# Token blocks turned by transposing transfers from block 3 on, value weights as fp32 by SP's queue, last residual on GpSimd

### Which function is being tuned?

```python
def hybrid_layer(x, ...):                       # x: (4, 4096, 1024) fp32
    h = rms_norm(x, g_pre)
    proj = h @ w_in                             # 1024 x 6144
    q, k, v, z_a, cb, cc, cx, z_c, ga, gc = split(proj)
    o = diff_attention(q, k, v, lam, slopes)    # 4 heads, two softmax maps, ALiBi, causal
    o = rms_norm(o, subln_gain) * (1.0 - lam_init)
    y_attn = (o * silu(z_a)) @ w_attn_o
    u = causal_depthwise_conv(cc * cx, conv_w)
    y_conv = ((cb * u) * silu(z_c)) @ w_conv_o
    y = sigmoid(ga + b_a) * y_attn + sigmoid(gc + b_c) * y_conv
    return x + rms_norm(y @ w_out, g_post)
```

### What was edited?

Blocks 3 to 31 are turned by transposing transfers (10 to 31 before). Blocks 1 and 2 are still turned by TensorE, but ScalarE copies them out of PSUM; block 0 and the short block stay with VectorE. From block 1 on TensorE transposes the next block ahead of the values, and VectorE norms three blocks ahead. The value weights come as four fp32 loads by SP's queue right behind the first block and the small constants, into memory that later holds keys, and ScalarE rounds them to bf16; SP's x loads no longer wait for them. ScalarE's function table is loaded before x lands. At the end, block 14 gets its residual on GpSimd, and the last block's root takes the first half's sum as its bias, so that the addition of the two halves' sums is not a step between.

```diff
-EARLY = 10
-DMA_FROM = 10
+DMA_FROM = 3
...
+        wv_in = [reg(kt_off + (4 + 4 * q) * K, 4 * K, F32).rearrange("p (a b) -> p a b", a=2) for q in range(4)]
...
+        def by_act(n):
+            return 1 <= n < DMA_FROM
...
+        def wait_stored(engine, n):
+            if by_act(n):
+                engine.wait_ge(s_act_ht, n)
+            else:
+                engine.wait_ge(s_ht, 1 if n == 0 else 2)
...
-            x_load(1)
-            sp.wait_ge(d_wv[0], 16)
-            x_load(2)
-            sp.wait_ge(d_wv[2], 16)
-            x_load(3)
-            for n in range(4, 13):
+            for q in range(4):
+                engine.dma_start(out=wv_in[q], in_=w_wide[0][:, q * 1024:(q + 1) * 1024].rearrange("p (a b) -> p a b", a=2)).then_inc(d_wv[q], 16)
+            for n in range(1, 13):
+                if n >= NX:
+                    turn_block(n - NX)
                 x_load(n)
...
-                    pe.wait_ge(d_wv[kc // 2], 16)
+                    pe.wait_ge(s_wv, kc // 2 + 1)
...
-                if n < EARLY:
+                if n == 0:
                     values(n)
                     transposes(n + 1)
                 else:
...
-            for n in range(3):
-                statistics(n)
+            act.wait_ge(s_eps, 1)
+            engine.activation(out=sd0[:, 39:40], in_=S_EPSD, func=AF.Square).then_inc(s_warm, 1)
+            statistics(0)
+            for q in range(4):
+                act.wait_ge(d_wv[q], 16)
+                engine.copy(out=wv[q], in_=wv_in[q]).then_inc(s_wv, 1)
+            statistics(1)
+            statistics(2)
             tile = 0
             for n in range(NBLK):
-                if n <= EARLY:
+                if by_act(n + 1):
+                    kd, i = BLOCKS[n + 1]
+                    act.wait_ge(s_turned, stored(n + 1))
+                    dst = hTo[:, :, i * 128:(i + 1) * 128] if kd == 0 else hTp[(i // 4) % 2][:, :, (i % 4) * 128:(i % 4 + 1) * 128]
+                    engine.copy(out=dst, in_=bank_bf16(stored(n + 1) % 2).rearrange("p (a b) -> p a b", a=KC)).then_inc(s_act_ht, 1)
+                if n <= DMA_FROM:
                     statistics(n + 3)
-                if n >= EARLY:
+                if n >= DMA_FROM:
                     statistics(n + 4)
...
-            act.wait_ge(s_tail, 3)
-            out_root(n)
+            act.wait_ge(s_tail, 1)
+            act.wait_ge(s_osq, n + 2)
+            engine.activation(out=sdf[:, n:n + 1], in_=ssf[:, n + 1:n + 2], func=AF.Sqrt, bias=S_HALF, scale=1.0 / D).then_inc(s_oroot, 1)
...
             norm(1)
+            norm(2)
             for n in range(NBLK):
-                if n < EARLY:
+                if n == NBLK - 2:
+                    store_block(n + 1)
+                if BLOCKS[n][0] != 2:
                     store_values(n)
-                    store_block(n + 1)
-                    norm(n + 2)
-                else:
-                    store_block(n + 1)
-                    if n == EARLY:
-                        norm(n + 2)
-                    if BLOCKS[n][0] != 2:
-                        store_values(n)
-                    norm(n + 3)
+                norm(n + 3)
...
-                if n == NB - 2:
-                    ve.wait_ge(s_oscale, n + 1)
-                    ve.wait_ge(s_oadd, n)
-                    ve.wait_ge(d_xres[b], 16 * (n // NOS + 1))
-                    engine.tensor_tensor(out=ostage[b], in0=ostage[b], in1=xres[b], op=ALU.add).then_inc(s_oadd, 1)
...
+                if half == 0:
+                    engine.tensor_scalar(out=S_HALF, in0=ssf[:, n:n + 1], scalar1=1.0 / D, scalar2=4.0 * EPS, op0=ALU.mult,
+                                         op1=ALU.add).then_inc(s_tail, 1)
                 engine.tensor_tensor(out=ostage[b][:, cols], in0=bank(b0 + half), in1=gpost[:, cols], op=ALU.mult).then_inc(s_tail, 1)
-            engine.tensor_tensor(out=ssf[:, n:n + 1], in0=ssf[:, n:n + 1], in1=ssf[:, n + 1:n + 2], op=ALU.add).then_inc(s_tail, 1)
...
-            for q in range(4):
-                engine.dma_start(out=wv[q], in_=w_wide[0][:, q * 1024:(q + 1) * 1024].rearrange("p (a b) -> p a b", a=2)).then_inc(d_wv[q], 16)
...
-            for n in range(NB - 2):
+            for n in range(NB - 1):
```

More of the change, by code:

```diff
@@ L717, in build_program @@
         S_NLAM = small[:, 8:9]
+        S_HALF = small[:, 9:10]
         S_NEGH = small[:, 12:16]
@@ L756, in build_program @@
         s_gpre = sem("gpre_copied")
+        s_warm = sem("function_table_loaded")
         s_square = sem("block_squared")
@@ L762, in build_program @@
         s_ht = sem("block_stored")
+        s_act_ht = sem("block_stored_by_scalar")
+        s_wv = sem("value_weights_rounded")
         s_vmm = sem("values_summed")
@@ L936, in block_ready @@
                 else:
-                    pe.wait_ge(s_ht, stored(n))
+                    wait_stored(pe, n)
             def transposes(n):
@@ L945, in transposes @@
                 if stored(n) > 2:
-                    pe.wait_ge(s_ht, stored(n) - 2)
+                    wait_stored(pe, [k for k in range(n) if not by_dma(k)][-2])
                 for kc in range(KC):
@@ L1281, in store_block @@
             def store_block(n):
-                if n >= NBLK or by_dma(n):
-                    return
                 kd, i = BLOCKS[n]
[L1285 to L1291, removed]
-                else:
-                    dst = hTh
+                dst = hTh if kd == 2 else hTo[:, :, i * 128:(i + 1) * 128]
                 ve.wait_ge(s_turned, stored(n))
@@ L1534, in vector_program @@
             ve.wait_ge(s_orecip, n + 1)
-            ve.wait_ge(s_tail, 2)
+            ve.wait_ge(s_tail, 3)
             ve.wait_ge(d_xres[b], 16 * (n // NOS + 1))
```

### Where does the old version spend its time?

One profiled execution on the slowest core, in us unless ns is written; L12 is line 12 of the kernel. 1 busy time (PEld: TensorE's weight loads), 2 busy tenths in 40 slices (PEclk: granted clock), 3 DMA queues, 4 the chain that ended last, 5 costly groups with the idle time before them and its releaser, 6 DMA issues.

```text
span 781.3 us, 16077 instructions; the slowest of 8 cores (776.8 to 781.3 us)
## 1 busy us (share of the span) xinstructions
PE 751.3 (96%) x5724; PEld 395.4 (51%) x5724; DVE 370.2 (47%) x833; ACT 439.4 (56%) x807; POOL 130.0 (17%) x159
## 2 busy tenths in 40 slices
PE   4799999999999999999999999999999999999996
PEld 1354444455565555556655666556444444444442
DVE  2665555221745638457565654656532222222435
ACT  2345554477777777767877778677322222222443
POOL 1100000100100101002010100001232333222563
PEclk9999999999999999999999999999999999999998
DMA  8959893721000001001010101001592222100686
GB/s 175 251 166 239 198 204 77 124 36 29 15 2 2 15 16 29 2 2 29 3 27 1 29 2 29 1 2 29 121 189 42 41 42 37 31 15 1 200 310 245
DMA packets 42080, 58.71 MB, mean 75 GB/s; under 512 B 25969, under 2 KB 26353, under 8 KB 41746
## 3 DMA queue, kind: packets, MB, share of 16 engines
q1 hardware_dynamic: 33794, 40.11, 18.6%
q0 software_dynamic: 8064, 17.31, 14.0%
q10 hardware_dynamic: 144, 0.26, 0.1%
HBM read 60.81 MB, written 8.39 MB: 89 GB/s over the span
## 4 chain that ended last, share of the span: by engine, by line
PE 92%; DVE 2%; DMA 2%; issue 2%; ACT 1%; POOL 0%; DVEq 0%; ACTq 0%; POOLq 0%; SPq 0%
PE psum L1077 15%; PE psum L1036 15%; PE psum L1121 14%; PE psum L969 10%; PE psum L1016 10%; PE psum L960 7%; PE psum L1155 7%; PE psum L1138 7%; PE psum L1060 4%; DMA arena<-w_wide 2%; ACT arena L1212 1%; DVE arena L1361 1%; PE psum L1072 0%; PE psum L948 0%; DVE arena L1295 0%
## 5 line engine op out<-in xcount | busy, mean ns | idle before, releaser
L1197 ACT ACTIVATE arena<-psum 128x256 bf16<-128x256 f32 (+2 forms) x504 | 280.4, 647 | 83.4 <-PE psum L1016 58.6
L1036 PE MATMUL psum<-arena 128*128 128x130 bf16 x2176 | 150.4, 221 | 0.9 <-DVE arena L1420 0.8
L1036 PEld LDWEIGHTS psum<-arena 128*128 128x128 bf16 x2176 | 129.6, 98 | 32.2 <-issue 19.1
L1077 PE MATMUL psum<-arena 128*128 128x512 bf16 x512 | 135.1, 381 | 3.8 <-DVE arena L1361 2.5
L1121 PE MATMUL psum<-arena 128*128 128x512 bf16 x512 | 115.9, 379 | 0.0
L1233 ACT ACTIVATE arena<-psum,arena 128x512 f32<-128x512 f32 x64 | 44.0, 687 | 120.4 <-PE psum L1121 120.4
L1016 PE MATMUL psum<-arena 64*128 64x512 bf16 (+3 forms) x640 | 96.4, 351 | 1.2 <-ACT arena L1188 0.8
L1506 DVE SCALAR_TENSOR_TENSOR arena<-arena,psum 128x512 f32<-128x512 f32 x64 | 43.7, 687 | 112.0 <-PE psum L1138 112.0
L969 PE MATMUL psum<-arena 128*128 128x512 bf16 x384 | 91.2, 380 | 0.7 <-DVE arena L1361 0.7
L1121 PEld LDWEIGHTS psum<-arena 128*128 128x128 bf16 x512 | 50.0, 98 | 60.0
L960 PE MATMUL psum<-arena 128*128 128x512 bf16 x256 | 65.6, 402 | 7.9 <-DVE arena L1295 5.5
(11 more groups left out here) (93 smaller groups left out, 611.6 us busy)
## 6 DMA issues: line engine op xcount, KB each, us to landing
arena<-x_perm SPq DMA_DIRECT2D x48, 512.0 KB, 5.9
arena<-w_chunk POOLq DMA_DIRECT2D x42, 256.0 KB, 4.3
out_own<-arena SPq DMA_DIRECT2D x15, 512.0 KB, 3.9
arena<-w_y POOLq DMA_DIRECT2D x8, 256.0 KB, 5.8
arena<-wo_r POOLq DMA_DIRECT2D x1, 2048.0 KB, 21.0
arena<-w_wide POOLq DMA_DIRECT2D x4, 256.0 KB, 11.1
arena<-w_wide POOLq DMA_DIRECT2D x1, 1024.0 KB, 10.3
arena<-gpost SPq DMA_DIRECT2D x1, 512.0 KB, 6.6
```

What stands on the lines that cost most here:

```text
L1036: mm = engine.matmul(acc, lhsT=PT[n % NPT][:, 2 * kd + m, cb * 128:(cb + 1) * 128], rhs=V[:, kd * 16 + j, h, :], start=(opened.get(bk) != ...
L1077: mm = engine.matmul(bank(bk), lhsT=ring[w % NR][:, k, :], rhs=hTo[:, k, S_ORDER[t] * 512:(S_ORDER[t] + 1) * 512], start=(k == 0), stop=(k ...
L1197: ins = engine.activation(out=PT[n % NPT][:, a0:a1, c0 * 128:c1 * 128], in_=psum[:, a0:a1, c0 * 128:c1 * 128], func=AF.Exp, bias=bias, sca ...
```

### How fast was the old version?

| | us |
|---|---|
| time, median of 3 (lowest to highest) | 781.79 (781.41 to 781.86) |
| the profiled execution's own time | 782.93 |
| its span, slowest core (all cores 776.8 to 781.3) | 781.3 |
| TensorE busy | 751.3 (96%) |
| VectorE, ScalarE, GpSimd busy | 370.2, 439.4, 130.0 |

### What did the forecast say?

The prediction took the front to be bound first by transfers, then by TensorE. Block 10 late +4.0, slow clock +0.5 and end -1.3 summed to +3.2 us, 785.0 us, range 775.5 to 789.5.

### Faster or slower?

Slower: a run takes 1.4% more time than it did.

| | before | after |
|---|---|---|
| time, median (lowest to highest), us | 781.83 (781.41 to 782.77) | 792.67 (791.48 to 794.15) |
| span of the profiled execution, slowest core, us | 781.3 | 792.6 |
| values of block 4 begin, eight cores, us | 29.8 to 34.4 | 43.3 to 46.7 |
| values of block 10 begin, eight cores, us | 55.5 to 60.1 | 68.6 to 72.1 |

The change makes the kernel slower: ratio 1.0137, 95% interval 1.012 to 1.0154, or 10.8 us. The forecast was slower by 3.2 us; 792.67 lies above its range. The two lower lines of the table are read from the timelines of TensorE. They show that the whole difference is there by block 10: on the slowest cores it begins 72.14 - 60.12 = 12.0 us late.

The account below looks back on a forecast made before the run.

Parts of the forecast that it names:

- A turned block stands behind five later x loads, so block 4 comes late: Front, SP's queue: block 4's turn lands at about 41.5, 7 us later; block 10 then starts 4 us late.
- the 4.7 us put for start and latency: In the estimate of block 4's landing: start 2.5 us and 2.2 of latency, added to the transfers ahead.
- Place in the queue: In SP's queue, block 4's turn stands behind five later x loads and lands 7 us later than 34.44.
- TensorE gains 3.1 us from block 4 to block 10 and stays the limit: Front, TensorE: six value blocks and seven tiles take 22.6 instead of 25.7 us; TensorE stays the limit afterwards.
- 0.5 beside it for a slow clock: Front, TensorE: after idling it comes back at the slow clock, costing perhaps 0.5 us more.
- 1.3 us are gained at the end: End: the last root no longer waits 1.91 us for VectorE; the shorter chain gains about 1.3.
- The other side: Front: turns come through between loads, TensorE is never starved, all gains are kept: 774 us; chance of faster 0.32.

### Why the prediction had the direction right and the size wrong

The main cause of the loss: the turns of blocks 3 to 9 are put into SP's queue in the first 50 us, when all transfer engines are full with x loads and with GpSimd's converting loads of key and query weights. TensorE then waits for block 4 until 43.3 to 46.7 us instead of 29.8 to 34.4. With blocks 3 to 9 turned by TensorE again and the rest of the change kept, the kernel took 778.82 us instead of 792.67: these seven turns cost 13.9 us, and all else in the change gains 0.45%.

**"A turned block stands behind five later x loads, so block 4 comes late": right, and too small.** The prediction added up the transfers ahead of block 4's turn and got 41.5 us, 7 us later than before; on the slowest core it is 46.74, 12.3 us later. The step that failed is two terms of that sum. A turn was priced by its bytes as half a load, 0.95 us; the packets of the turns of blocks 3 and 4 took 3.4 and 3.1 us of the 16 engines in the mean of the cores, 7.3 us for both on the slowest one instead of 1.9. And five converting loads were counted, 8.3 us, where all six had gone through by then, 11.3 us. Against that, a plain load was put at 1.9 us, the mean of a queue with 22 turns in it, and took 1.7. The sum was good up to block 3 (38.6 us by the prediction's terms, measured 36.6 to 39.6) because these errors still cancelled. From block 3 to block 4 it allowed 2.85 us for one x load and one turn; measured are 6.2 to 7.3 us on seven cores and 4.4 on the eighth. In that time on the slowest core the last converting load and most of an eleventh x load went through as well. The measured terms do not add up to the start of block 4 exactly, since packets overlap and the 4.7 us put for start and latency are partly hidden behind them.

A turn is dear for its bytes wherever it stood in these runs, and dearer in company. The later turns of the same kernel took 1.7 us, as much as a plain load of twice their bytes. With five of the six converting loads left out, the turns of blocks 3 and 4 still took 2.6 us each, against 3.4 and 3.1. That kernel took 783.19 us, and block 4 began 10.6 us earlier in the mean of the cores; most of that, 9.4 us, is the time that the packets of the left-out loads had taken themselves. The Trainium skill, in DMA: Bandwidth & Descriptors, section Queues, rings and completion order, says that an engine with work in several queues takes a packet from each in turn. No run here shows the order: between 28 and 36 us 415 packets of the converting queue took 61.1% of the engines and 890 of SP's queue 50.1%, which is not one for one. That a turn's small packets wait behind long converting ones is a guess. The Trainium skill, in Advanced Engine Details and Errata, section X-Bar Transpose (TRN2), says that transposing transfers are as fast as regular ones. Here the measurement decides against it: 1.7 us for the later turns and 2.2 for the early ones, against 1.7 for a plain load of twice the bytes.

**Place in the queue, or full engines?** The prediction's mechanism was place. With all turns four blocks ahead of the x load instead of six, the same transfers in another order, the kernel took 786.10 us; with three, 787.61. So place is worth about 8 us, and 0.8% remains against the kernel without early turns. Two explanations of that rest fit and were not told apart: the engine time of the turns themselves, and the shorter look-ahead of the x loads, which stand on the chain (7.11 us for one) when they are issued three blocks ahead. The gains do not add up (8 us by order, about 10 by leaving out converting loads, of 14): order and load are two ways to relieve the same queue.

**"TensorE gains 3.1 us from block 4 to block 10 and stays the limit": right, and given back.** Block 4 to block 10 was 25.7 us before and forecast as 22.6, with 0.5 beside it for a slow clock; it took 25.4. Nothing was wrong with the work taken out, seven transposes. But after the waits of 11.70 us for block 3 and 3.92 us for block 4 TensorE was at the 1.2 GHz level (granted clock 0.50). Block 4's values and the first tile took 6.57 us of the chain instead of 3.46, 3.1 us where 0.5 had been put: this term failed too.

**"1.3 us are gained at the end": the chain gained 1.35, the kernel 0.45.** The last root no longer waits for VectorE, as forecast, and from the last squares to the last store's issue it takes 3.55 us instead of 4.90. But block 14's residual takes 2.34 us on GpSimd and ends at 788.04, only 0.6 us ahead of the last block's first store at 788.66. The last store needs 3.27 us from its issue to the end of the span instead of 2.37. That the stores of blocks 14 and 15 meet in the transfer engines is argued from the timeline; no run isolates it.

**The other side, 774 us with the turns coming through between the loads:** no kernel with early turns came near it. With the turns of blocks 3 to 9 issued three blocks ahead of the x load, block 4 began at 31.8 to 34.9 us, little later than before, but block 10 at 60.8 to 66.4, and the kernel took 791.53 us. The gain that the other side counted on TensorE's path came in the kernel without early turns, where block 10 begins at 53.4 to 56.5 us instead of 55.5 to 60.1; that start gain of the other edits was not in the prediction at all.

### What carries over to other kernels?

Moving work from a compute engine to transfers pays only in a stretch where the transfer engines have time left: read the DMA share window by window, and price a transposing transfer by what the packets of one took in a trace, not by its bytes, and count every load that will be under way beside it. A transfer on the critical path that is issued into the queue of the prefetches waits for those ahead of it: moving the turns forward in the queue gave back 8 of 14 us here. Add the slow clock to every wait that you put in front of TensorE: here 3 us for 16 us of waiting.

### What did the runs show of the hardware that was not expected?

- A transposing transfer of 256 KB took 3.15 us from issue to landing on quiet engines, and 18.17 us on full ones, and held SP's issue for 8.50 us instead of 1.24.
- The packets of one of the first seven turns of the kernel after took 1.2 to 4.4 us of the 16 engines, 3.4 and 3.1 in the mean of the cores for the first two; a plain load of twice the bytes took 1.7 in the mean.
- The engines' share stayed above 1.0 from 28 to 36 us, at 120 GB/s in one window of 4 us where x loads and converting loads had 232: a full share says nothing of the bytes moved.
- The granted clock was 0.98 in 44 to 46 us, with TensorE idle, and 0.50 from 46 to 52, while it worked off block 4: the second, short wait of 3.92 us was followed by the slow clock as well as the long one of 11.70.
